# Merging the start-up stages of a fused three-block fp32 network and moving where weight loads are issued

### Which function is being tuned?

```python
def first_block(x, c, ada_w, ada_b, norm_mix, norm_ffn, w_in, ...):
    c_act = jax.nn.silu(c)
    for l in range(DEPTH):                      # two layers
        mod = c_act @ ada_w[l] + ada_b[l]       # 1024 x 6144 weights per layer
        sh1, sc1, g1, sh2, sc2, g2 = jnp.split(mod[:, None, :], 6, axis=-1)
        h = rmsnorm(x, norm_mix[l]) * (1.0 + sc1) + sh1
        x = x + g1 * mixer(h, w_in[l], gm_ws[l], gm_bs[l], gm_vnorm[l],
                           out_norm_a[l], out_norm_b[l], w_out[l])
        h = rmsnorm(x, norm_ffn[l]) * (1.0 + sc2) + sh2
        x = x + g2 * peer_ffn(h, peer_wq[l], peer_k1[l], peer_k2[l], peer_u[l], peer_v[l])
    return rmsnorm(x, final_norm)
```

### What does the change do?

The constants stage and the first modulation stage become one stage, `begin`. In it SyncE issues modulation weights from the start; `c` and the identity are loaded ahead of the other constants, so that `silu(c)` does not wait for them; `x` is squared, scaled and transposed there on ScalarE, GpSimd and TensorE, so that `mix_in0` only has to apply the modulation to the transposed tiles. Of the main ring, `begin` issues two chunks (`ahead=2`), where the old modulation stage issued six. `mix_in0` and `mix_in1` issue their own ten chunks' remainder and no chunk of the next stage (`ahead=0`, before 4); the attention stages, whose code is unchanged and issues up to six chunks ahead, therefore load the four `w_out` chunks too. With `ahead=0` the side chunks are spread evenly over the main chunks (`pace` 2 in place of 3). For `mix_in0` this gives 32 side chunks over 8 main chunks both before and after, six per main chunk before and four after; its main chunks are the 7th to the 14th before and the 3rd to the 10th after. For `mix_in1` it is four per main chunk before and after.

```diff
@@ -109,7 +109,7 @@
     [("conv_w_2", KERN * 4)],
     [("gm_bs", 16), ("out_norm_a", 8), ("out_norm_b", 8), ("ffn1_norm_2", 16), ("mix_norm_2", 16),
      ("ffn2_norm_2", 16), ("conv_b_2", 4), ("conv_ln_g_2", 4), ("conv_ln_b_2", 4), ("pool_scale_2", 4)],
-    [("ssm_norm_w_3", 16), ("conv_b_3", 32), ("c", 8)],
+    [("ssm_norm_w_3", 16), ("conv_b_3", 32)],
     [("ada_b", 96)],
 ]
 
@@ -260,9 +260,10 @@
         last = min(len(self.chunks), end + ahead)
         side_last = min(self.side_end, self.side_taken + side + SIDE_RING) if side is not None else self.side_issued
         side_first, first = self.side_issued, self.issued
+        pace = 2 if ahead == 0 else 3
         for n in range(first, last):
 
-            due = side_last if name == "ahead" else side_first + -(-(side_last - side_first) * 3 * (n - first + 1) // (2 * (last - first)))
+            due = side_last if name == "ahead" else side_first + -(-(side_last - side_first) * pace * (n - first + 1) // (2 * (last - first)))
             self.load_side(sp, min(due, side_last))
             if hold and n == end:
                 sp.wait_ge(*hold)
@@ -400,10 +401,11 @@
                 ins.then_inc(S.n_tr, 1)
         self.keep_clock(bank, pause)
 
-    def evacuate_tiles(self, eng, ops, S, odd, scale, shift, first=None):
+    def evacuate_tiles(self, eng, ops, S, odd, scale, shift, first=None, turned=False):
         for b in range(NB):
             for g in (odd,):
-                eng.wait_ge(S.n_tr, 2 * b + g + 1)
+                if not turned:
+                    eng.wait_ge(S.n_tr, 2 * b + g + 1)
                 for j in range(4):
                     k = 4 * g + j
                     out = self.hT[:, k, b * P:(b + 1) * P]
@@ -545,73 +547,88 @@
         return (S.p_free0, S.p_free1)[j % 2]
 
 
-    def load_constants(self):
+    def begin(self):
+
+
         nc, a = self.nc, self.a
-        with ExitStack() as ctx, self.stage("rows turned turned_out") as (block, S):
+        group = KT * SIDE_GROUP
+        with ExitStack() as ctx, self.stage("rows c_turned turned turned_out silu sq ms rstd xn x_turned summed columns", "ahead", side=group, ahead=2) as (block, S):
             rows = self.sb("param_rows", [P, len(PARAM_GROUPS), P], ctx=ctx)
+            crow = self.sb("c_rows", [KT, P], ctx=ctx)
+            c_landed = nc.alloc_semaphore("c_landed")
+            x_landed = nc.alloc_semaphore("x_landed")
             loads = nc.alloc_semaphore("const_landed")
-            dmas = [(self.cst[:], a["shape_consts"])] + [
-                (self.X[:], a["x"][0].rearrange("(b p) d -> p b d", p=P))]
-            for g, group in enumerate(PARAM_GROUPS):
+            dmas = [(self.cst[:, P:], a["shape_consts"][:, P:])]
+            for g, group_rows in enumerate(PARAM_GROUPS):
                 at = 0
-                for name, count in group:
+                for name, count in group_rows:
                     src = a[name]
                     flat = src.rearrange(" ".join("abc"[:len(src.shape)]) + " -> (" + " ".join("abc"[:len(src.shape)]) + ")")
                     dmas.append((rows[at:at + count, g, :], flat.rearrange("(r p) -> r p", p=P)))
                     at += count
-
-            @block.sync
-            def _(sp):
-                sp.wait_ge(loads, 16 * len(dmas))
-                self.load_side(sp, SIDE_RING)
+            pairs = len(PARAM_GROUPS) // 2
+
+            @block.scalar
+            def _(act):
+                act.dma_start(crow[:], a["c"].rearrange("a d -> (a d)").rearrange("(k p) -> k p", p=P)).then_inc(c_landed, 16)
+                act.dma_start(self.cst[:, 0:P], a["shape_consts"][:, 0:P]).then_inc(c_landed, 16)
+                act.dma_start(self.X[:], a["x"][0].rearrange("(b p) d -> p b d", p=P)).then_inc(x_landed, 16)
+                nc.scalar.preload_act_table_set("silu_and_others")
+                act.wait_ge(S.c_turned, 1)
+                nc.scalar.activation(self.cact[:], self.PS[:, 3, 0:KT], ACT.Silu).then_inc(S.silu, 1)
+                act.wait_ge(S.rows, 1)
+                for dst, src in dmas:
+                    act.dma_start(dst, src).then_inc(loads, 16)
+                act.wait_ge(x_landed, 16)
+                for b in range(NB):
+                    nc.scalar.activation(self.xn[:, b, :], self.X[:, b, :], ACT.Square, accum_out=self.ms[:, b:b + 1])
+                nc.scalar.drain().then_inc(S.sq, 1)
+                act.wait_ge(S.rstd, 1)
+                for b in range(NB):
+                    nc.scalar.activation(self.xn[:, b, :], self.X[:, b, :], ACT.Copy, scale=self.rstd[:, b:b + 1]).then_inc(S.xn, 1)
+                act.wait_ge(S.columns, 1)
+                nc.scalar.copy(self.first_mod[:], self.PS[:, 3, 0:2 * KT])
 
             @block.vector
             def _(ve):
                 nc.vector.memset(rows[:], 0.0).then_inc(S.rows, 1)
+                ve.wait_ge(S.silu, 1)
+                self.sum_side(ve, group // 2)
                 ve.wait_ge(S.turned, 1)
-                for g in range(len(PARAM_GROUPS)):
-                    ins = nc.vector.tensor_copy(self.prm[:, g, :], self.PS[:, g, 0:P])
+                for g in range(pairs):
+                    ins = nc.vector.tensor_copy(self.prm[:, 2 * g:2 * g + 2, :].rearrange("p g n -> p (g n)"), self.PS[:, g, 0:2 * P])
                 ins.then_inc(S.turned_out, 1)
-
-            @block.scalar
-            def _(act):
-                act.wait_ge(S.rows, 1)
-                for dst, src in dmas:
-                    act.dma_start(dst, src).then_inc(loads, 16)
-                act.wait_ge(loads, 16 * len(dmas))
+                self.sum_side(ve, group // 2)
+                nc.vector.drain().then_inc(S.summed, 1)
+
+            @block.gpsimd
+            def _(pool):
+                pool.wait_ge(S.sq, 1)
+                nc.gpsimd.tensor_scalar(self.ms[:], self.ms[:], 1.0 / D, EPS, ALU.mult, ALU.add)
+                nc.gpsimd.drain()
+                pool.wait_ge(loads, 16 * len(dmas))
+                nc.gpsimd.tensor_tensor(self.rstd[:], self.ms[:], self.neghalf[:, 0:NB], ALU.pow).then_inc(S.rstd, 1)
 
             @block.tensor
             def _(pe):
+                pe.wait_ge(c_landed, 32)
+                nc.tensor.transpose(self.PS[:, 3, 0:KT], crow[:], self.ident[0:KT, 0:KT]).then_inc(S.c_turned, 1)
                 pe.wait_ge(loads, 16 * len(dmas))
                 for g in range(len(PARAM_GROUPS)):
-                    ins = nc.tensor.transpose(self.PS[:, g, 0:P], rows[:, g, :], self.ident)
+                    ins = nc.tensor.transpose(self.PS[:, g // 2, (g % 2) * P:(g % 2 + 1) * P], rows[:, g, :], self.ident)
                 ins.then_inc(S.turned, 1)
-
-
-    def ada_start(self):
-
-
-        nc = self.nc
-        group = KT * SIDE_GROUP
-        with self.stage("silu summed columns", "ahead", side=group) as (block, S):
-            @block.scalar
-            def _(act):
-                nc.scalar.activation(self.cact[:], self.col("c"), ACT.Silu).then_inc(S.silu, 1)
-                act.wait_ge(S.columns, 1)
-                nc.scalar.copy(self.first_mod[:], self.PS[:, 0, 0:2 * KT])
-
-            @block.vector
-            def _(ve):
-                ve.wait_ge(S.silu, 1)
-                self.sum_side(ve, group)
-                nc.vector.drain().then_inc(S.summed, 1)
-
-            @block.tensor
-            def _(pe):
+                for b in range(NB):
+                    pe.wait_ge(S.xn, b + 1)
+                    for k in range(KT):
+                        nc.tensor.transpose(self.PS[:, 4 + 2 * b + k // 4, (k % 4) * P:(k % 4 + 1) * P],
+                                            self.xn[:, b, k * P:(k + 1) * P], self.ident)
+                pe.wait_ge(S.turned_out, 1)
+                pe.wait_ge(self.side_used, group - 4)
+                self.keep_clock(2, 18)
                 pe.wait_ge(S.summed, 1)
-                self.sum_columns(self.PS[:, 0, 0:KT], 0)
-                self.sum_columns(self.PS[:, 0, KT:2 * KT], 1).then_inc(S.columns, 1)
-                self.keep_clock(1, 14)
+                self.sum_columns(self.PS[:, 3, 0:KT], 0)
+                self.sum_columns(self.PS[:, 3, KT:2 * KT], 1).then_inc(S.columns, 1)
+                self.keep_clock(2, 6)
 
 
     def ffn(self, name, gain=None, layer_norm=None, after=4, gain_next=None):
@@ -1014,13 +1031,16 @@
 
             group = KT * SIDE_GROUP
             bias = self.col("ada_b")[:, 6 * KT * l:]
-            with self.stage("n_ms n_rstd n_xn n_tr n_hT p_free0 p_free1 v_ms v_rstd", f"mix_in{l}", side=2 * group,
-                            ahead=4) as (block, S):
+            with self.stage("n_ms n_rstd n_xn n_tr n_hT p_free0 p_free1 v_ms v_rstd n_mod", f"mix_in{l}", side=2 * group,
+                            ahead=0) as (block, S):
                 jobs = [("T", 512), ("T", 512), ("F", 512), ("F", 512), ("T", 512)]
 
                 @block.tensor
                 def _(pe):
-                    self.norm_tensor(pe, S)
+                    if l == 0:
```

(18 more changed lines are left out.)

### What did one profiled run look like?

How to read it: one execution, slowest core, us unless ns; L and a number is a source line. 1 busy time by engine, 2 the same in 40 slices (tenths; PEclk the granted TensorE clock), 3 DMA queues, 4 the chain that set the end, 5 groups by cost and what they waited for, 6 DMA issues and landing times. The chain is left out here.

```text
span 3757.8 us, 38808 instructions
## 1 busy us (share of the span) xinstructions
PE 3267.3 (87%) x14268; PEld 2327.3 (62%) x14268; DVE 2233.7 (59%) x3767; ACT 1123.4 (30%) x1715; POOL 1033.2 (27%) x1086
## 2 busy tenths in 40 slices
PE   5996677778997577778999999999999999998998
PEld 4672222224664222223888888888788889887887
DVE  5678766645648866554655655545645548564654
ACT  0212211111212111111444444433543336544443
POOL 0027777764016777776000000000000000200000
PEclk9999899999999899999999999999999999999999
DMA  9569999999739999999653355554355545254453
GB/s 359 205 224 404 404 409 409 410 409 363 295 136 356 405 409 409 409 409 389 212 186 122 104 187 175 185 171 148 96 190 169 190 157 170 70 166 146 162 187 122
DMA packets 402058, 951.45 MB, mean 253 GB/s; under 512 B 30652, under 2 KB 171488, under 8 KB 401632
## 3 DMA queue, kind: packets, MB, share of 16 engines
q0 software_dynamic: 147456, 536.94, 36.3%
q1 hardware_dynamic: 245088, 397.09, 31.6%
q10 hardware_dynamic: 9344, 15.22, 1.2%
HBM read 948.06 MB, written 1.07 MB: 253 GB/s over the span
## 5 line engine op out<-in xcount | busy, mean ns | idle before, releaser
L1547 PE MATMUL PS<-v_rows,xn 128*128 128x512 f32 x1944 | 908.4, 611 | 354.9 <-DMA v_rows<-in_peer_v_dram,peer_ids 348.0
L1547 PEld LDWEIGHTS PS<-v_rows,xn 128*128 128x128 f32 x1944 | 356.4, 193 | 905.8 <-issue 503.6
L1649 DVE CUSTOM_DVE_ANT_0 u_rows<-u_rows,PS 128x1024 f32<-128x1024 f32 x512 | 621.2, 1220 | 353.0 <-DMA u_rows<-in_peer_u_dram,peer_ids 322.8
L814 DVE TENSOR_TENSOR ring_lo<-ring,ring_hi 128x2048 fp32r<-128x2048 f32 x192 | 439.2, 2292 | 253.1 <-ACT ring_hi L744 252.7
L1717 POOL DMA_INDIRECT u_rows<-in_peer_u_dram,peer_ids x512 | 486.5, 950 | 263.1 <-issue 143.7
L1717 POOL DMA_INDIRECT v_rows<-in_peer_v_dram,peer_ids x512 | 489.4, 956 | 161.3 <-issue 149.2
L650 PE MATMUL PS<-ring_hi,hT_hi 128*128 128x512 f32 x1056 | 417.6, 395 | 0.8 <-DVE hT_lo L854 0.8
L744 ACT CAST ring_hi<-ring 128x2048 fp32r<-128x2048 f32 x192 | 365.5, 1913 | 156.3 <-PE PS L650 156.3
L650 PE MATMUL PS<-ring_hi,hT_lo 128*128 128x512 f32 x1056 | 412.0, 390 | 0.0
L650 PE MATMUL PS<-ring_lo,hT_hi 128*128 128x512 f32 x1056 | 411.5, 390 | 0.0
L1609 ACT ACTIVATE xn<-cst,xn 128x128 f32<-128x128 f32 x486 | 161.3, 392 | 703.7 <-PE PS L1547 656.1
(11 more groups left out here) (446 smaller groups left out, 4846.8 us busy)
## 6 DMA issues: line engine op xcount, KB each, us to landing
ring<-in_ffn_w_gate_dram SPq DMA_DIRECT2D x132, 512.0 KB, 3.9
ring<-in_ffn_w_up_dram SPq DMA_DIRECT2D x132, 512.0 KB, 4.9
ring<-in_ffn_w_down_dram SPq DMA_DIRECT2D x66, 1024.0 KB, 4.9
ring<-in_w_in_dram SPq DMA_DIRECT2D x64, 1024.0 KB, 5.1
ada_ring<-in_ada_w_dram SPq DMA_DIRECT2D x96, 512.0 KB, 8.7
ring<-in_peer_wq_dram SPq DMA_DIRECT2D x16, 1024.0 KB, 7.1
ring<-in_c_w_in_dram SPq DMA_DIRECT2D x14, 1024.0 KB, 5.0
ring<-in_w_out_dram SPq DMA_DIRECT2D x8, 1024.0 KB, 14.0
```

The source lines that it names most:

```text
L814: nc.vector.tensor_tensor(halves(c)[1], slot, halves(c)[0], ALU.subtract).then_inc(S.w_lo, 1)
L1547: ins = nc.tensor.matmul(self.PS[:, 2 * b + h, :], diag[:, r % NDIAG, :], rowsV[:, m % VRING, h * BANK:(h + 1) * BANK], start=(n % (slots ...
L1649: ins = nc.vector.tensor_tensor_reduce(rowsU[:, m % URING, :], rowsU[:, m % URING, :], H[b], 1.0, 0.0, ALU.mult, ALU.add, dots[:, e:e + 1])
```

### What were the times without the change?

| what | value |
|---|---|
| median of 3 runs | 3758.68 us (3754.93 to 3759.12) |
| the profiled execution: its own time, its span | 3759.64 us, 3757.8 us |
| TensorE matmul busy | 3267.3 us (87%) |
| VectorE busy | 2233.7 us (59%) |
| ScalarE busy | 1123.4 us (30%) |
| DMA, first of 40 slices (94 us each) | 9 tenths busy, 359 GB/s |
| modulation weight loads | 96 of 512 KB |
| w_in weight loads, all blocks | 64 of 1024 KB, median 5.1 us from issue to landing |

### Did it help?

The kernel now needs 0.72% more time.

| | before | after |
|---|---|---|
| median of 8 runs | 3758.94 us (3754.93 to 3765.27) | 3787.21 us (3780.60 to 3792.91) |
| span of the profiled execution | 3757.8 us | 3777.6 us |
| its own time | 3759.64 us | 3779.39 us |

The ratio is 1.0072, with a 95% interval of 1.0061 to 1.0084: the change makes the kernel slower by about 27 us. The profiled execution of after took less than any of these eight runs, and its span is 19.8 us longer than that of before.

What follows compares the result with a forecast made beforehand. The prediction took modulation weights to bound the kernel before `mix_in0`, and TensorE from there. Its terms, -18 - 2 + 24 = +4 us, gave 3762 us, range 3748 to 3775.

Steps and rivals of the forecast that it cites:

- Projections 18 us earlier: Start of `mix_in0`: modulation loads moved to about 1 us, sums ending near 32, projections starting at about 41, 18 us earlier.
- some delay around the constants: Start stage: VectorE's 16 sums cost about 20 us plus an unsized delay at the constants, ending near 32 us.
- The stage's tail 2 us shorter: End of the `mix_in0` stage: some 2 us of issuing loads leave its tail.
- Two late chunks, 24 us in all: `mix_in0`: eighth chunk 7.5 to 10.5 us late, ninth about 12; with 9, 12 and an allowance of 3, 24 us lost.
- landing: `mix_in0`: time for a late main chunk to land after its issue, taken as 5 to 8 us for the eighth.
- The chunks that were late before these two: `mix_in0`: an allowance of 3 us for chunks that are late before job 2.
- The second layer's projections unchanged: `mix_in1`: it keeps its order, so its change in time stays near zero.
- The sum: Whole kernel: -18 for the start, -2 for the tail, +24 for late chunks, giving +4 us.
- The way named as the strongest to the other side: `mix_in0`: side slots refill early, both late chunks cost under 5 us each, time falls to 3745 us; faster given 0.18.

### Why was the prediction wrong?

The prediction was no difference, +4 us in a range of about -11 to +16 us, and the kernel became 27 us slower (ratio 1.0072, 1.0061 to 1.0084). The main cause is the order in which SyncE issues loads in the first layer's projection stage. The forecast had this cause, but its sum was wrong in two terms: it let the projections start 18 us earlier, where they started 6.0 earlier, and it put the loss in the projections at 24 us, where it was 31.1. With the change, two main chunks are in hand when the stage starts in place of six, so the eighth and ninth chunk stand in the queue behind side loads that wait for VectorE's sums, and VectorE's next sums come only after the eviction of the projection job before (five jobs of two chunks each, counted from 0). TensorE stood 9.96 and 14.52 us for these two chunks. With only the order changed, so that two side loads rather than four stand ahead of each main chunk, the waits were gone and the kernel took 3751.78 us, 0.9982 (0.9970 to 0.9993) of the kernel before; the attention's first matmul then came 7.5 us earlier than before the change, which is what the earlier start and the shorter tail are worth. With only the prefetch moved and the old start stages kept it took 3791.86 us, 1.0085 of before; with only the start stages merged, 0.9996.

Point by point, by the two profiled executions:

- **Projections 18 us earlier: wrong.** They started at 53.25 us, 6.0 us earlier than before (59.23), and not at 41. This is the step that failed first. The prediction let the 16 modulation sums end near 32 us, with "some delay around the constants"; they ended at 41.1. The step had VectorE wait too little for the constants: they were issued by 14 us but landed at 28.4, and VectorE stood 8.36 us for them between two halves of the sums. With all sums made in one go ahead of that wait, they ended at 32.7 us, so the forecast's 32 left the constants no wait at all. The constants were late at least in part because modulation loads of the other queue moved at the same time: from 14 to 21 us the DMA moved 377 GB/s at a share of 1.03, and with the later modulation loads held back until the constants had landed, the constants' transposes began at 22.7 us. What made up the rest of their delay is not shown. The sums are 9 of the 12 us that are missing; the other 3 lie behind them, where the forecast had 9 us from the last sum to the first projection and the trace has 12.1. Even with the sums at 32.7 us the next stage started only at 45.6 in place of 47.8, since transposes and matmuls that only keep the clock kept TensorE's column sums back until 39.0. About 2 us go at the start of the projection stage: ScalarE issues four loads before its evictions, which began at 50.30 us, 2 us behind VectorE's, and the first projection waits for them:

```profile
50.30 2.90 ACT L422 ACTIVATE hT<-PS,mod,modA 128x128 f32<-128x128 f32 x8 [4.86 <-issue]
```

- **The stage's tail 2 us shorter: right.** From the last projection to the attention's first matmul it was 3.9 us before and 1.8 after.
- **Two late chunks, 24 us in all: right in mechanism, too small.** The stage's projections took 100.2 us in place of 69.1, so 31 were lost. The eighth chunk was issued 9.3 us after job 2's eviction began (96.82 to 106.14), as forecast from the 9.4 us of before, and cost 9.96 us, inside the forecast of 7.5 to 10.5. The ninth was issued 6.5 us after job 3's eviction began (123.19 to 129.70), where the forecast had 6.2, and cost 14.5 us in place of 12. Both took 8.0 to 8.4 us from issue to first use, where the forecast had 5 to 8 us for landing. The chunks that were late before these two cost 1.9 us in three short waits (the forecast allowed 3), so the waits are 26.4 us in total. The other 4.7 us is longer work, for which the forecast had no term: the eighth chunk's matmuls took 8.63 us and the last two chunks' 15.82, against 7.15 and 13.90 without a long wait before them. These are 3.4 us; for most of the rest, a chunk that ran by itself took 7.15 us, where four in a row before took 27.79, or 6.95 each.
- **The second layer's projections unchanged: right.** They took 71.6 us before and 71.2 after (first matmul to last).
- **The sum.** The forecast was -18 - 2 + 24 = +4. The traces give -6.0 - 2.1 + 31.1 = +23.0 us at the attention's first matmul (132.23 before, 155.25 after). Of this miss of 19 us the start makes 12 and the late chunks 7. Behind that, the distance between the two executions was between 19.8 and 24.0 us at the points compared, and they end 19.8 us apart. The medians are 28.3 us apart; where the other runs lose the rest is not shown by these traces.

The way named as the strongest to the other side, that both late chunks cost under 5 us each, did not happen.

The granted clock of TensorE in stretches of the kernel after shows part of the longer work (columns: busy us of PE, PEld, DVE, ACT, POOL with counts, granted clock, DMA share, GB/s), and below it the matmuls of the eighth chunk alone (min/median/max ns):

```profile
53.00:97.00 44.00, 42.25 (x128) 24.00 (x128) 21.35 (x19) 4.94 (x7) 0.00 (x0) 1.00 1.00 386
...
114.00:124.00 10.00, 8.63 (x32) 7.07 (x32) 0.81 (x2) 0.00 (x0) 0.00 (x0) 0.82 0.13 51
...
137.00:144.00 7.00, 6.33 (x11) 2.86 (x12) 0.00 (x0) 0.00 (x0) 0.00 (x0) 0.69 1.00 390
144.00:154.00 10.00, 10.00 (x30) 4.74 (x29) 0.00 (x0) 0.47 (x1) 0.00 (x0) 1.00 0.04 12
```

```profile
L452 PE MATMUL PS<-hT,ring x32: 379/379/794, 114.5 to 122.8; 128*128 128x256 f32 x32
```

In the 44 us of nearly unbroken projections the clock is 1.00. After the waits of 10 and 14.5 us the stretches have 0.82 and 0.69, and the slowest matmul of the eighth chunk takes 794 ns where the median is 379, a factor of two, which is the ratio of the two clock levels (1.2 and 2.4 GHz). The last stretch is back at 1.00.

On the constants the Trainium skill, page "DMA: Bandwidth & Descriptors", section "Issuing engines are not separate DMA queues", says that DMAs started by different engines "will ultimately run on the same 16 DMA engines and interleave with each other". The traces agree: loads issued from ScalarE's queue landed 5.7 us earlier when SyncE's were held back.

### What carries over to other kernels?

Where one engine issues two kinds of loads in a fixed order, write down for each load which event frees its slot: a load that waits for a slow consumer also holds every load behind it, so put ahead of an urgent load only those whose slots will be free by then; here two side loads ahead of each main chunk in place of four were enough. Before taking chunks out of a prefetch, check whether the chunks that are left move behind such a wait; here 32 side loads spread over eight main chunks were harmless with six chunks in hand and cost 31 us with two. When large loads are moved to the front, what is loaded beside them comes later, and a step that waits for it gains less than the loads were moved; here the loads moved forward by 13 us and the projections by 6.

### What was not expected of the hardware?

Loads on a second queue came much later beside the modulation loads: a table of constants of 1144 KB and some 260 KB of parameter rows, issued from 6.6 to 14.0 us, landed at 28.4 us. Before the change, with no modulation loads beside them, they landed 4 us after their last issue (issued from 1.7 to 10.4, used at 14.1). Holding back the later modulation loads gave 5.7 us of this back. And a late chunk cost more than its wait: after 10 and 14.5 us of standing, TensorE spent 1.5 and 1.9 us more on the same matmuls, with a granted clock of 0.82 and 0.69 in those stretches.
